# HGRN's forget-gate block first in the weight stream, its chain begun on it alone, and HGRN's input and gate blocks ahead of RWKV's value block

**Profile.** One profiled execution on the slowest core, in us unless ns is written; L12 is line 12 of the kernel. 1 busy time (PEld: TensorE's weight loads), 2 busy tenths in 40 slices (PEclk: granted clock), 3 DMA queues, 4 the chain that ended last, 5 costly groups with the idle time before them and its releaser, 6 DMA issues.

```text
span 3850.4 us, 49233 instructions
## 1 busy us (share of the span) xinstructions
PE 3738.7 (97%) x19952; PEld 3166.3 (82%) x19952; DVE 2246.8 (58%) x3533; ACT 1799.4 (47%) x2523; POOL 117.7 (3%) x61
## 2 busy tenths in 40 slices
PE   9999999999999999999999999999999799999998
PEld 7886778787899998778888888888987678888887
DVE  4666666676566647764444444676566564445444
ACT  6565545455454435454444444545335254444443
POOL 0000000000010000000000000020000000000000
PEclk9999999999999999999999999999999799999999
DMA  7655446563655225446666655544234256666655
GB/s 231 199 166 175 141 152 180 164 176 116 189 167 154 75 76 160 159 144 189 191 189 189 201 193 195 166 142 138 78 98 147 100 163 191 189 189 189 203 192 169
DMA packets 341428, 628.37 MB, mean 163 GB/s; under 512 B 21088, under 2 KB 63024, under 8 KB 340432
## 3 DMA queue, kind: packets, MB, share of 16 engines
q1 hardware_dynamic: 331920, 611.53, 52.6%
q10 hardware_dynamic: 9280, 13.69, 1.1%
HBM read 623.04 MB, written 2.10 MB: 162 GB/s over the span
## 4 chain that ended last, share of the span: by engine, by line
PE 91%; DVE 4%; ACT 3%; issue 1%; DMA 1%; POOL 0%; ACTq 0%; SPq 0%; DVEq 0%; POOLq 0%
PE bank L647 77%; PE bank L775 2%; DVE weights_low L541 1%; PE bank L1355 1%; PE bank L1452 1%; PE bank L2596 1%; PE bank L2610 1%; PE bank L2609 1%; ACT weights_high L528 1%; PE bank L2177 1%; PE bank L1435 1%; PE bank L2554 0%; PE bank L1358 0%; DVE arena L2187 0%; POOL stat L732 0%
## 5 line engine op out<-in xcount | busy, mean ns | idle before, releaser
L541 DVE TENSOR_TENSOR weights_low<-weights,weights_high 128x1024 fp32r<-128x1024 f32 (+3 forms) x1176 | 1397.7, 1198 | 989.2 <-ACT weights_high L528 978.9
L528 ACT ACTIVATE weights_high<-weights 128x1024 fp32r<-128x1024 f32 (+3 forms) x1176 | 1205.3, 1030 | 1296.4 <-PE bank L647 1244.6
L647 PE MATMUL bank<-weights_high,x_high 128*128 128x512 f32 (+3 forms) x2816 | 1112.6, 395 | 12.2 <-DVE x_low L780 3.8
L647 PE MATMUL bank<-weights_low,x_high 128*128 128x512 f32 (+3 forms) x2816 | 1084.4, 385 | 0.0
L647 PE MATMUL bank<-weights_high,x_low 128*128 128x512 f32 (+3 forms) x2816 | 1084.1, 385 | 0.0
L647 PEld LDWEIGHTS bank<-weights_high,x_high 128*128 128x128 f32 x2816 | 534.2, 190 | 123.0 <-issue 17.6
L647 PEld LDWEIGHTS bank<-weights_low,x_high 128*128 128x128 f32 x2816 | 533.5, 189 | 102.2
L647 PEld LDWEIGHTS bank<-weights_high,x_low 128*128 128x128 f32 x2816 | 535.1, 190 | 93.2
L647 PE MATMUL bank<-x_high,weights_high 128*128 128x256 f32 x960 | 279.2, 291 | 12.2 <-DVE arena L676 5.5
L647 PE MATMUL bank<-weights_high,ff_high 128*128 128x512 f32 x704 | 274.1, 389 | 0.0
L647 PE MATMUL bank<-weights_low,ff_high 128*128 128x512 f32 x704 | 273.9, 389 | 0.0
(11 more groups left out here) (383 smaller groups left out, 3525.3 us busy)
## 6 DMA issues: line engine op xcount, KB each, us to landing
weights<-in_w_in_dram SPq DMA_DIRECT2D x208, 512.0 KB, 3.7
weights<-in_w_ffn_gate_dram SPq DMA_DIRECT2D x176, 512.0 KB, 3.7
weights<-in_w_ffn_up_dram SPq DMA_DIRECT2D x176, 512.0 KB, 3.7
weights<-in_w_ffn_down_dram SPq DMA_DIRECT2D x176, 512.0 KB, 3.6
weights<-in_w_out_dram SPq DMA_DIRECT2D x128, 512.0 KB, 3.7
weights<-in_even_w_in_dram SPq DMA_DIRECT2D x88, 512.0 KB, 3.6
weights<-in_odd_w_in_dram SPq DMA_DIRECT2D x80, 512.0 KB, 3.6
weights<-in_mem_w_kv_dram SPq DMA_DIRECT2D x32, 512.0 KB, 3.9
```

The costliest lines, as they stand in the source:

```text
L528: self.high_mark[g] = self.high_split.count(act.ran(nc.scalar.activation(high, raw, ACT.Copy)), act.clock)
L541: self.low_mark[g] = self.low_split.count(dve.ran(nc.vector.tensor_tensor(low, raw, high.bitcast(F32), ALU.subtract)), dve.clock)
L647: ins = pe.ran(nc.tensor.matmul(out, l, r, start=(u + c + x + y == 0), stop=(u == blk.n - 1 and c == UNIT - 1 and y == 1)))
```

**Starting point.**

- profiled execution: 3851.68 us, span 3850.4 us
- TensorE matmul busy: 3738.7 us, 97% of the span
- VectorE, ScalarE busy: 58%, 47%
- mean granted TensorE clock: 0.982 of full speed
- chain that ended last: TensorE 91%, of it L647 77%
- TensorE waits for L1987, whole span: 23.2 us in 3 waits
- of them in layer 0, from 1590 us on: 5.2 us, one wait
- of them in layer 1, from 3010 us on: 18.0 us, two waits, the longest 9.7 us
- layer 1, 3000 to 3080 us: TensorE busy times granted clock, summed over eight slices of 10 us: 42.0 of 80 us
- layer 0: start of the first HGRN step L2107: 1073.3 us
- layer 0: L2231 at 1192.5 us, the evacuation L665 ahead of L2247: 1216.1 us

**Task.**

```python
for l in range(DEPTH):                                  # DEPTH = 2
    u = rms_norm_2(h, norm_pre_mix[l])
    p = (u @ w_in[l]).astype(jnp.float32)               # 2048 x 7952
    p_ret, p_hgrn, p_ml, p_rw = split_cols_2(p, GROUP_COLS)
    o_ret = retention_group(p_ret)
    o_hgrn = hgrn2_group(p_hgrn, lower_bounds[l], hgrn_norm_w[l])
    o_ml = mlstm_group(p_ml, ...)
    o_rw, v_first = rwkv7_group(p_rw, v_first, ...)
    mixed = jnp.concatenate([o_ret, o_hgrn, o_ml, o_rw], axis=-1) @ w_out[l]
    h = h + rms_norm_2(mixed, norm_post_mix[l])
    u = rms_norm_2(h, norm_pre_ffn[l])
    ffn = (jax.nn.silu(u @ w_ffn_gate[l]) * (u @ w_ffn_up[l])) @ w_ffn_down[l]
    h = h + rms_norm_2(ffn, norm_post_ffn[l])

def hgrn2_group(p, lb, norm_w):
    q, f, i, g = split_cols_2(p, HGRN_SPLIT)            # 512 each
    log_f = jnp.logaddexp(jnp.log(lb), jnp.log1p(-lb) + jax.nn.log_sigmoid(f))
    k = (1.0 - lb) * jax.nn.sigmoid(-f)
    o = chunked_hgrn2(to_heads(jax.nn.silu(q)) * HEAD_DIM_2 ** -0.5, to_heads(k), to_heads(i), to_heads(log_f))
    return head_rms(from_heads(o), norm_w) * jax.nn.sigmoid(g)
```

**Change tried.** In `plan_layer` HGRN's f block goes ahead of its q block (and takes banks 0 to 3, q takes banks 4 to 7), and the g block `hgrn(1, ...)` goes ahead of RWKV's v block and of its small block `rwl`; `hgrn(0, ...)`, the i block, stood ahead of both already. The order was q, f, rwr, rwk, i, rwv, rwl, g; it becomes f, q, rwr, rwk, i, g, rwv, rwl. In `hgrn` the chain begins on f alone; the wait for q, its Silu and its scaling go behind the cumulated sum and the exponents of level 0, just ahead of the first product of k and q.

```diff
@@ plan_layer
-        for k in range(2):
-            self.features(n + "hg" + "qf"[k], L.hT, W, 4 * GW + k * GW, 4, self.features_out(lambda j, k=k: room(HG, 4 * k + j), L.pre), 4 * k, scale=L.pre)
+        for k in (1, 0):
+            self.features(n + "hg" + "qf"[k], L.hT, W, 4 * GW + k * GW, 4, self.features_out(lambda j, k=k: room(HG, 4 * k + j), L.pre), 4 - 4 * k, scale=L.pre)
         rwkv(0)
         rwkv(1)
         hgrn(0, ACT.Copy)
+        hgrn(1, ACT.Sigmoid)
         rwkv(2)
         self.features(n + "rwl", L.hT, W, rw + 3 * GW, 2, self.features_out(lambda j: room(M4_AT, 12 + j), L.pre), scale=L.pre)
-        hgrn(1, ACT.Sigmoid)
@@ hgrn
-        yield from self.need(nm + "hgq", nm + "hgf")
-        self.ready([nm + "hgq", nm + "hgf"], act, dve)
+        yield from self.need(nm + "hgf")
+        self.ready([nm + "hgf"], act, dve)
         yield from self.meet()
@@
         act.did(nc.scalar.activation(k, f, ACT.Sigmoid, scale=-1.0))
-        act.did(nc.scalar.activation(q, q, ACT.Silu))
         act.seq(nc.scalar.activation(E0, f, ACT.Abs))
@@
         dve.wait_ge(act.now(), m)
-        dve.did(nc.vector.tensor_scalar(q, q, HD2 ** -0.5, None, ALU.mult))
@@
         act.wait_ge(dve.now())
-        wanted = [dve.now()]
-        yield wanted
-        pe.wait_ge(*wanted)
@@
         exponents(0)
+        yield
+        yield from self.need(nm + "hgq")
+        self.ready([nm + "hgq"], act, dve)
+        dve.wait_ge(act.did(nc.scalar.activation(q, q, ACT.Silu)))
+        wanted = [dve.did(nc.vector.tensor_scalar(q, q, HD2 ** -0.5, None, ALU.mult))]
+        yield wanted
+        pe.wait_ge(*wanted)
         yield from multiply(-1, k, q)
```

**Effect.** Run time went down by 1.2%.

The changed kernel takes 3797.39 us (median of four runs, 3792.01 to 3809.32) against 3839.71 us (four runs, 3828.3 to 3843.67): a ratio of 0.9875, with a 95% interval from 0.984 to 0.9909. That is 42 us less, and 2 us beyond the low end of the range forecast (3799 us).

What follows compares the result with a forecast made beforehand. The prediction took TensorE, busy 97% of the span, to bound the kernel, with gains only where it stands still or runs slow. Layer 1's 22 us plus layer 0's 8 us made 30 us, for 3811 us, between 3799 and 3828 us.

Steps and rivals of the forecast that it cites:

- TensorE bounds the kernel and the gain lies where it stands still at the end of the mixers: Whole kernel: TensorE busy 97% of the span; 38 us lost in layer 1 between 3000 and 3080 us.
- Beginning on f saves about 25 us: Layer 1's chain start: first block evacuated from 2438.2 us, chain begins at 2466.6 us; beginning on f saves about 25 us.
- the wait for the gate block goes: HGRN in layer 1: its stand from 2603.6 to 2616 us goes with the gate block ahead of RWKV's.
- RWKV then waits for its own last block: RWKV in layer 1: last block complete about 2618 us, mixing ends near 2624 us instead of 2648.6, about 25 us earlier.
- Layer 0 needs only its 8 us: Layer 0's gap near 1635 us: costs about 8 us with its lower clock and closes whole.
- Nothing behind it waits for the stream: Layer 1 behind RWKV's mixing: retention ends some 22 to 25 us earlier, a little lost to sharing TensorE with out blocks.
- The term of 22 us for layer 1: Layer 1's share of the forecast gain: 22 us, from retention ending some 22 to 25 us earlier.
- The sum of 30 us: Whole kernel: 22 us plus layer 0's 8 us, with a higher clock near 3070 us as a small extra.
- The strongest opposite case: New plan puts q steps before high copies; TensorE waits for weight units in both layers: about 3850 us; slower had 0.03.

**Why the prediction was right in direction and too small.**

The main cause of the measured gain: the chain of small work (HGRN, RWKV, mLSTM, retention) now reaches the end of layer 1's mixers so early that the stream of weight matmuls no longer runs dry there. TensorE lost 40.2 us in that tail to two gaps and the half clock around them, and loses 2.3 us now. When the chain of the changed kernel was held back by two weight blocks ahead of RWKV's tanh in layer 1, both gaps and 39.1 us of lost time came back and the kernel took 3832 us. The kernel before took 3849 us on that chip, and by its ratio of 0.9875 the changed kernel would take 3801 us there, so the hold took back about 31 of 48 us. What it left is the 8 us of layer 0, which it didn't touch, and some 10 us of layer 1.

Times "in the layer" are counted from the first update of the norm ahead of it (L1911, at 2409.3 us before and 2401.4 us after in layer 1).

Point by point:

- *TensorE bounds the kernel and the gain lies where it stands still at the end of the mixers.* Right: the tail holds 37.9 of the 46.0 us that layer 1 got shorter in the traces.
- *Beginning on f saves about 25 us, and the wait for the gate block goes.* Right: the chain begins 23.0 us earlier in the layer, and HGRN's product follows at once. The early start is worth little without the gate block: with f first and the gate block left behind, HGRN stood 30 us for it and the kernel gained 11 us. The gate block is worth most of the change without the early start: moved alone, it gained 38 us.
- *RWKV then waits for its own last block, so the chain is about 25 us earlier at its tanh, not 38.* Right: 28.2 us in the layer.
- *Layer 0 needs only its 8 us.* Right: layer 1 begins 7.9 us earlier, although retention's last step in layer 0 came 42.1 us earlier.
- *Nothing behind it waits for the stream, so retention in layer 1 ends some 22 to 25 us earlier, a little of it lost.* This is the step that failed. It carried the lead at the tanh unchanged to the end and even took some off, and retention's last step came 65.6 us earlier in the layer. The term of 22 us for layer 1 measured 46.0 us, 37.9 us of them in the tail. The sum of 30 us measured 42 us between the medians and 53.1 us between the two traces. That the miss was no larger is owed to a ceiling: the forecast itself had 38 us lost in layer 1's tail and 8 us in layer 0's, and a lead beyond what the tail has to give buys nothing.

Where the lead grew, from 28.2 to 65.6 us:

- mLSTM's attention gives 13.8 us. Its 16 outputs took 65.1 us before, from 2939.0 us on, beside out blocks (blocks of `w_out`, first evacuated at 2942.9 us). They take 51.3 us now, from 2883.5 to 2934.8 us, ahead of those blocks (first evacuated at 2942.8 us). TensorE was busy nearly throughout both; 191 weight matmuls (48.1 us) lay between the outputs before and 144 (36.6 us) do now. That the price of the out blocks' evacuations sets this number is shown in part: with those evacuations cut to 32 columns, and the kernel before otherwise, it was 151 (38.6 us) and the attention took 54.8 us. But being beside out blocks isn't the whole of it, since the chain held by two blocks ran its attention wholly beside them, with full evacuations, in 57.9 us and with 146 weight matmuls.
- From the tanh to mLSTM's first output the chain took 19.4 us less. In layer 1 this followed the gate block's place, not how early the chain was: 285 to 286 us in the kernels with that block behind `rwl`, 260 to 267 us in those with it ahead, two of them with the chain held back. It is no rule, for in layer 0 the kernels with the block ahead took longer here (258 to 262 against 252 to 254 us). In layer 1 of before TensorE's mean clock over RWKV's halves was 0.94, after it 0.98, in stretches where it stood nowhere idle. Three slices of before in the middle of RWKV (busy us of PE, PEld, DVE, ACT, POOL, then clock, DMA share, GB/s):

```profile
2760.00:2770.00 10.00, 10.00 (x72) 9.11 (x71) 1.66 (x4) 1.52 (x4) 0.00 (x0) 0.84 0.18 54
2770.00:2780.00 10.00, 10.00 (x37) 9.06 (x37) 0.87 (x1) 1.71 (x4) 0.27 (x1) 0.50 0.19 52
2780.00:2790.00 10.00, 10.00 (x54) 8.78 (x54) 4.40 (x7) 4.17 (x6) 1.63 (x1) 0.80 0.38 105
```

  8.6 us are lost here, and 2.4 us in the slice that answers in the changed kernel:

```profile
2730.00:2740.00 10.00, 10.00 (x55) 8.27 (x53) 0.88 (x1) 2.21 (x5) 1.90 (x1) 0.76 0.14 37
```

  Then, between mLSTM's Silu and its first output, the plan put 132 weight matmuls before and 110 after (the stretch took 38.7 and 30.9 us). The plan is static, and moving one block rearranged it far behind that block: the kernel with f first alone has, within one matmul, the counts of before in each of the four stages from the tanh on. Why the plan comes out better in layer 1 with the gate block ahead, and how regular the low clock in RWKV is, stays open. With the chain held by two blocks some 10 us of layer 1's gain stayed; that is what the new plan gave with the tail's loss back in place.
- Retention gives the last 4.2 us: from mLSTM's last output to retention's first weighted score 41.3 us before and 37.1 us after; from there to its last step 24.3 us in both.

A new cost was not forecast: just before 2611.9 us TensorE now waits 4.7 us for L676, the evacuation of RWKV's small block `rwl`, which stands in VectorE's queue behind low parts of weights and RWKV's mixing steps of its first pieces (L2371), since the chain and this block now meet. The slices from 2600 to 2620 us lose 7.6 us in the changed trace, and the gain stands net of it.

The strongest opposite case, extra steps for q in front of the high copies, did not come: the longest wait of TensorE for a weight unit is 3.0 us in both traces.

On the clock, the granted clock of 0.50 in the slices with gaps is the lower of the two levels, 1.2 GHz, and it followed TensorE's standing idle in both gaps. The Trainium skill, TensorE: Matmul & The Clock Gate, section "What's actually happening", says that the array's clock is throttled by default and that activity releases it; by that, a gap is paid for twice, and the trace agrees: of the 40.2 us lost in before's tail TensorE stood still for 26.7 us, and 13.5 us more went while it worked at the lower clock. The forecast counted both.

**What to carry to other kernels.**

Where one static stream keeps the bound engine busy and a serial chain of small work runs beside it, look for the place where the stream runs dry, then count what the chain waits for on its way there; moving one awaited block ahead of one not yet needed can be worth far more than that wait. Don't carry a lead unchanged to the end: ask what the chain will run beside when it comes earlier, since the same 16 steps took 65.1 us with 191 weight matmuls planned between them and 51.3 us with 144. Ask too how much the dry place has to give: a lead of 65.6 us made the layer 46.0 us shorter, one of 42.1 us in layer 0 only 7.9 us. And where a planner orders everything at build time, compare the counts of instructions between fixed steps of the chain, as a moved block changes them far behind its own place.

**What the runs showed of the hardware that was not expected.**

TensorE's clock fell to 0.50 in a stretch in which TensorE was busy 10.00 of 10 us, in the middle of RWKV (2770 to 2780 us in before). Up to 2757 us the chain's matmuls of 128 columns had run back to back at a clock of 1.00. From then on the chain's matmuls had 64 columns, some on 64 rows, between groups of weight matmuls of 344 columns, and TensorE was still busy 5.00 of 5 us in every stretch. The clock was 1.00 up to 2765 us, and the same weight matmul grew near 2767 us:

```profile
2765.45 0.32 PE L647 MATMUL bank<-weights_high,x_low 128*128 128x344 f32 x1
...
2767.71 0.49 PE L647 MATMUL bank<-weights_high,x_low 128*128 128x344 f32 x1
```

A busy share of 100% in the record thus did not hold the clock up here. What did bring it down wasn't tried. The Trainium skill, Perfetto Trace Analysis, section "Identifying the Most-Contended Engine", warns that matmul busy time is no good measure of how near TensorE is to its roofline, which it puts down to pipelining; the trace agrees with the warning, with half the clock at full busy time.
